# Value projections of a hybrid decoder step: the two weight halves of a chunk in one 512-column matmul, its sums brought out by two engines

**Profile.** How to read it: one execution, slowest core, us unless ns; L and a number is a source line. 1 busy time by engine, 2 the same in 40 slices (tenths; PEclk the granted TensorE clock), 3 DMA queues, 4 the chain that set the end, 5 groups by cost and what they waited for, 6 DMA issues and landing times.

```text
span 1177.8 us, 21827 instructions
## 1 busy us (share of the span) xinstructions
PE 1166.9 (99%) x9177; PEld 1110.2 (94%) x9177; DVE 757.5 (64%) x1396; ACT 393.0 (33%) x577; POOL 2.3 (0%) x7
## 2 busy tenths in 40 slices
PE   9999999999999999999999999999999999999997
PEld 8999999999999999999999999999999999999996
DVE  6855568675777655664664667777777764333678
ACT  6243232133443322333333223323333321112544
POOL 0000000000000000000000000000000000000000
PEclk9999999999999999999999999999999999999998
DMA  6342232422313366554443542122122133222232
GB/s 221 113 146 88 93 108 90 144 73 93 113 68 109 122 226 225 179 175 143 148 141 130 179 148 72 72 87 93 72 85 95 62 119 133 91 92 97 72 108 82
DMA packets 48962, 138.56 MB, mean 118 GB/s; under 512 B 5460, under 2 KB 25108, under 8 KB 39776
## 3 DMA queue, kind: packets, MB, share of 16 engines
q1 hardware_dynamic: 16392, 89.39, 21.8%
q10 hardware_dynamic: 32472, 47.77, 11.9%
HBM read 113.15 MB, written 23.81 MB: 116 GB/s over the span
## 4 chain that ended last, share of the span: by engine, by line
PE 94%; issue 2%; DVE 2%; ACT 1%; DMA 1%; ACTq 0%; POOL 0%; POOLq 0%; DVEq 0%
PE ps L782 33%; PE ps L810 10%; PE ps L808 6%; PE ps L811 6%; PE ps L809 6%; PE ps L911 6%; PE ps L788 6%; PE ps L812 5%; PE ps L917 3%; PE ps L829 2%; PE aux L1074 1%; DMA xT<-in_xT 1%; PE aux L1138 1%; PE aux L1034 1%; PE aux L1062 1%
## 5 line engine op out<-in xcount | busy, mean ns | idle before, releaser
L782 PE MATMUL ps<-apair,whi 128*128 128x288 f32 x1728 | 275.1, 298 | 0.6 <-ACT mq L2090 0.5
L782 PEld LDWEIGHTS ps<-apair,whi 128*128 128x128 f32 x1728 | 243.4, 189 | 4.8 <-issue 2.0
L1189 DVE TENSOR_TENSOR wlo<-wraw,whi 128x2048 fp32r<-128x2048 f32 (+1 forms) x82 | 176.1, 2147 | 74.8 <-ACT whi L1935 70.5
L1935 ACT ACTIVATE whi<-wraw 128x2048 fp32r<-128x2048 f32 (+1 forms) x87 | 156.4, 1797 | 106.9 <-PE ps L812 52.5
L810 PE MATMUL ps<-apair,whi 128*128 128x512 f32 x336 | 132.1, 393 | 0.0
L808 PE MATMUL ps<-apair,whi 128*128 128x320 f32 x336 | 105.0, 313 | 0.0
L811 PE MATMUL ps<-apair,wlo 128*128 128x320 f32 x336 | 104.2, 310 | 0.0
L809 PE MATMUL ps<-apair,whi 128*128 128x320 f32 x336 | 103.8, 309 | 0.0
L782 PE MATMUL ps<-apair,wlo 128*128 128x288 f32 x448 | 96.0, 296 | 0.0
L812 PE MATMUL ps<-apair,wlo 128*128 128x256 f32 x336 | 95.1, 283 | 0.0
L812 PEld LDWEIGHTS ps<-apair,wlo 128*128 128x128 f32 x336 | 63.2, 188 | 14.2
(11 more groups left out here) (415 smaller groups left out, 2090.6 us busy)
## 6 DMA issues: line engine op xcount, KB each, us to landing
wraw<-in_w_in SPq DMA_DIRECT2D x31, 1024.0 KB, 4.9
wraw<-in_w_up SPq DMA_DIRECT2D x21, 1024.0 KB, 4.9
gate_scratch<-stg ACTq DMA_DIRECT2D x32, 288.0 KB, 3.0
gt<-gate_scratch ACTq DMA_DIRECT2D x32, 288.0 KB, 2.9
wraw<-in_w_pgate SPq DMA_DIRECT2D x6, 1024.0 KB, 4.7
wraw<-in_w_down SPq DMA_DIRECT2D x8, 704.0 KB, 4.1
wraw<-in_w_down SPq DMA_DIRECT2D x8, 640.0 KB, 3.8
out_C_s<-st ACTq DMA_DIRECT2D x16, 256.0 KB, 3.0
```

What stands on the lines that cost most here:

```text
L782: mm = nc.tensor.matmul(ps[:, t % 2, a, 0:HALF], w, x(k)[:, a * HALF:(a + 1) * HALF], start=f, stop=e)
L1189: V.tensor_tensor(wlo[:, s, 0:n], wraw[:, s, 0:n], f32(whi[:, s, 0:n]), ALU.subtract)\
L1935: A.activation(whi[:, s, 0:n], wraw[:, s, 0:n], ACT.Copy).then_inc(split_hi, 1)
```

**Old kernel.**

| what | before |
|---|---|
| time, median of 3 | 1179.3 us |
| profiled execution | 1179.56 us, its span 1177.8 us |
| PE busy | 1166.9 us (99%) |
| PEld busy | 1110.2 us (94%) |
| DVE busy | 757.5 us (64%) |
| ACT busy | 393.0 us (33%) |
| chain that ended last, by engine | PE 94%, issue 2%, DVE 2%, ACT 1%, DMA 1% |
| of it, high-weight matmuls of the value stages (L911) | 6% |
| of it, low-weight matmuls of the value stages (L917) | 3% |
| granted clock | 0.997 |

**Computes.**

```python
a = rmsnorm(h, W['norm_mix_g'][i])          # 512 prompt tokens and 64 sample tokens, D_MODEL = 1024
z = a @ W['w_in'][i]
mq, mk, mv, mi, mf, mo, gq, gk, gv, glr, gg, ga, gb = jnp.split(z, SPLIT_IDX, axis=-1)
mv = mv.reshape(B, S, M_HEADS, M_DV)        # 4 heads of 256 columns
...
gv = gv.reshape(B, S, G_HEADS, G_DV)        # 4 heads of 256 columns
```

**Change tried.** For chunks 1, 2 and 3 of every value unit, `whi` and `wlo` (now two halves of one tensor `wpair`) are read as one moving operand of 2 x 256 columns: one matmul with ahi as the stationary operand puts ahi*whi in the left half of the PSUM bank and ahi*wlo in the right half, and a matmul of 256 columns adds alo*whi on the left. A tile is then 8 matmuls of 512 columns and 8 of 256. ScalarE scales the left half into the destination for each of these tiles; then VectorE adds the right half, scaled, in a second instruction, and only that frees the PSUM buffer. Chunk 0 keeps its three passes, and is brought out by ScalarE in `mv` and VectorE in `gv`; chunk 4 is unchanged. The order of `sched` is not changed.

```diff
--- before.py
+++ after.py
@@ -54,7 +54,8 @@
 NGT = 4
 WARM_PRODUCTS = 15
 IDLE_PRODUCTS = 7
-V_BY_VECTOR = {"mv": (1, 3), "gv": (0, 1, 3)}
+V_BY_VECTOR = {"mv": (), "gv": (0,)}
+V_IN_TWO = (1, 2, 3)
 UW = 2048
 NORM_MIX, NORM_M, NORM_G, NORM_FFN, NORM_PLE, NORM_OUT = range(6)
 PROMPT_LEVELS = [16, 8, 4, 2, 1, 64, 32]
@@ -307,8 +308,8 @@
         convst = put("convst", [P, FT, NB, 2])
         stat = put("stat", [P, 4, NC + 1])
         wraw = put("wraw", [P, 2, UW])
-        whi = put("whi", [P, 2, UW], F32R)
-        wlo = put("wlo", [P, 2, UW], F32R)
+        wpair = put("wpair", [P, 2, 2, UW], F32R)
+        whi, wlo = wpair[:, 0], wpair[:, 1]
         X = where[0]
         fm = [P, KT, T]
 
@@ -477,6 +478,7 @@
         r32_in = sem("r32_in")
         fm_ready = sem("fm_ready")
         v_ready = sem("v_ready")
+        v_first = sem("v_first")
         vlow_in = sem("vlow_in")
         p_pre = sem("p_pre")
         p_exp = sem("p_exp")
@@ -902,6 +904,15 @@
                         out = ps[:, t % 2, 0, 0:DV]
                         if n == NC:
                             pe.wait_ge(both_ready, 1)
+                        if n in V_IN_TWO:
+                            for k in range(KT):
+                                cols = slice(k * DV, (k + 1) * DV)
+                                nc.tensor.matmul(ps[:, t % 2, 0, :].rearrange("p (e c) -> p e c", e=2), ahi[:, k, t0:t0 + ln],
+                                                 wpair[:, :, w, cols], start=k == 0, stop=False)
+                                mm = nc.tensor.matmul(out, alo[:, k, t0:t0 + ln], whi[:, w, cols],
+                                                      start=False, stop=k == KT - 1)
+                            mm.then_inc(tile_ready, 1)
+                            continue
                         if n < NC:
                             passes = (ahi[:, :, t0:t0 + ln], alo[:, :, t0:t0 + ln]), (ahi[:, :, t0:t0 + ln],)
                         else:
@@ -1180,7 +1191,7 @@
             dve.wait_ge(init_done, 1)
 
             lv = 0
-            ng = {"gt": 0, "stg": 0, "tn": 0, "vs": 0, "wide": 0}
+            ng = {"gt": 0, "stg": 0, "tn": 0, "vs": 0, "wide": 0, "two": 0}
 
             def lo_part(u):
 
@@ -1533,6 +1544,15 @@
                     elif kind not in ("mv", "gv"):
                         if s[1]:
                             evac(kind, i, t)
+                    elif i[1] in V_IN_TWO:
+                        h, c = i
+                        ng["two"] += 1
+                        dve.wait_ge(v_first, ng["two"])
+                        dst = vm[:, c, h, 0:DV] if kind == "mv" else vg[:, c, h, :]
+                        V.scalar_tensor_tensor(dst, ps[:, t % 2, 0, DV:], rscol[:, c:c + 1], dst, ALU.mult, ALU.add)\
+                            .then_inc(tile_free[t % 2], 1)
+                        dve.wait_ge(tile_free[t % 2], t // 2 + 1)
+                        dve.sem_inc(v_ready, 1)
                     elif i[1] in V_BY_VECTOR[kind]:
                         h, c = i
                         if kind == "gv" and h == 0:
@@ -2067,7 +2087,7 @@
                             A.activation(vm[:, 0:NC, :, DV], ones[:, 0:NC * H]
                                          .rearrange("p (c h) -> p c h", h=H), ACT.Copy)
                             A.activation(vm[:, NC, 0:2, DV], ones[:, 0:2], ACT.Copy)
-                        if kind == "gv" and h == 0 and c == 2:
+                        if kind == "gv" and h == 0 and c == 1:
 
                             act.wait_ge(cp_out, 16)
                             act.wait_ge(aux_ready, job_at[("m1", NC - 1)] + 4)
@@ -2081,6 +2101,9 @@
                                          scale=rscol[TS:, NC:NC + 1]).then_inc(vlow_in, 1)
                             continue
                         dst = (vm if kind == "mv" else vg)[:, c, h, 0:DV]
+                        if c in V_IN_TWO:
+                            A.activation(dst, ps[:, tt % 2, 0, 0:DV], ACT.Copy, scale=rscol[:, c:c + 1]).then_inc(v_first, 1)
+                            continue
                         A.activation(dst, ps[:, tt % 2, 0, 0:DV], ACT.Copy, scale=rscol[:, c:c + 1])\
                             .then_inc(tile_free[tt % 2], 1)
                         act.wait_ge(tile_free[tt % 2], tt // 2 + 1)
```

**Outcome.** Run time went up by 0.59%.

The changed kernel takes 1186.39 us (median of 6 runs, 1185.38 to 1187.16) against 1179.34 us before (1179.1 to 1180.03, 6 runs): it is 7.05 us slower, a ratio of 1.0059 with a 95% interval of 1.0049 to 1.007. The profiled execution took 1185.75 us, its span 1184.0 us, against 1179.56 and 1177.8 before, so the two traces differ by 6.2 us. The mean granted clock of that execution was 0.997; the other five of the changed kernel show 0.995 or 0.996, and there is no trace of them.

A forecast was written before the change was run, and what follows sets the result against it. The prediction took TensorE to bound the kernel, with no idle time worth naming in both value stages. Its terms, -2 + 2.6 + 1.2 + 0.8 + 0.5, gave about +3 us: 1182.5 us, range 1179.2 to 1186.5.

The forecast's parts named there:

- The saving: All 24 paired value tiles: merging two 256-column matmuls into one of 512 gives back 0.01 us a pair, about 2 us.
- The waits in the third gv unit: Third gv unit: chunk 3 waits about 2.6 us for chunk 1's buffer; the next unit's first tile about 1.2 us more.
- The wait in the first gv unit: First gv unit: ScalarE issues a DMA until 228.79, chunk 3's two steps end late, the next tile waits some 0.8 us.
- The mv stage: mv, at a place like those in gv, behind the logarithm of the decays: may cost half a microsecond.
- The way to the other side: Value stages: engines' queues shift enough that buffers come free in time; only the saving stays, and the time is 1177.3 us.

**Why the prediction was right in direction and too small in size.**

**The main cause.** The kernel became 7.05 us slower (1179.34 to 1186.39 us) because a PSUM buffer of a value tile is now free only after ScalarE's copy and VectorE's add, one after the other, and both engines work through their programs in order. At three places of the gv stage one of the two steps stood behind other work, and TensorE, which had no gap there, waited 2.1 + 2.6 + 1.1 us. In the mv stage it waited about 1 us more, also for VectorE. With only the order of the entries at the three gv places moved, and no instruction taken out, the kernel took 1178.87 us. The two steps without the merging took 1187.41 us, the merging without the second step 1177.96 us.

The forecast was +3 us, a time of 1182.5 us in a range of 1179.2 to 1186.5. The measured median lies 0.11 us inside the upper end, and three of the six executions lie above it; that it fell inside is luck. What the sum had too small is told below, term by term.

The Trainium skill's page "PSUM — Partial Sum Buffer", section "Engine vs sequencer instructions", says that the queues of ScalarE and VectorE are strictly first in, first out. The trace agrees: in the changed kernel a copy whose tile was ready at about 250.9 us started at 255.25, straight behind the exponentials.

**The saving: right in kind, too large.** The forecast took 0.24 us for two matmuls of 256 columns and 0.23 for one of 512, from the up-projection, hence 2 us in all; that difference of 0.01 us is no larger than the last digit of its rows. Measured with the merging alone it is 1.37 us, 0.057 us for each of 24 tiles. In the gv stage a step of one 512-column and one 256-column matmul takes 0.353 us (the eight of one tile start at 247.89, 248.24, 248.60 up to 250.36), against 3 x 0.12 = 0.36 before. The columns are the same, and only the spacing of one instruction is saved.

The Trainium skill's page "TensorE: Matmul & The Clock Gate", section "Back-to-back issue gap", gives N / 2.4 + 2.5 ns as the gap of a single, isolated matmul at the warm clock; as an estimate from that page the merge would save about 2.5 ns a pair, 0.5 us in 192 pairs. The runs show more, 1.37 us, and 120 ns for 256 columns where that formula gives 109.

**The waits in the third gv unit: right.** The forecast had 2.6 us ahead of chunk 3, for ScalarE's copy of chunk 1 behind the decay's exponentials, and 1.2 us ahead of the next unit, for VectorE's last add behind the decay products. The trace has 2.6 and 1.1. With ScalarE's copy alone moved ahead of the exponentials the first of them is gone and the kernel took 1183.95 us, 2.44 us less.

**The wait in the first gv unit: the term that was mis-sized.** The forecast had 0.8 us, for ScalarE's copy of chunk 3 behind DMA issues that ended at 228.79 before. It measured 2.1 us, because the issues moved too. Chunk 1's copy, also behind DMA issues, came late, so VectorE's low half began at 222.94 instead of 221.48. VectorE then had a new add for chunk 2 ahead of the state update, and the update began at 225.77 instead of 224.18. The stores wait for that update, and their issues ended at about 230.5. The forecast laid the new step on the old timetable; but each delayed step sets the start of the next engine's, and two such delays in a row came to 1.7 us. The waiting tile itself would have started some 0.4 us later than before (its predecessor ended near 229.6), so the wait grew by 1.3 us.

**The mv stage: right that there was a small loss, wrong about the place.** The forecast had half a microsecond behind the logarithm of the decays. The trace has no wait behind the logarithm; its waits come to 1.0 us, at two other places, so that the forecast was near is luck. It has about 0.4 us (idle time of the weight loads, `PEld ps L922 <- DVE vm L1552: 0.4, 1, 0.4`; the list of TensorE's matmuls leaves it out) where chunk 2's add stands behind VectorE's low half (begun at 93.17, 2.29 us long), and 0.6 us ahead of an attention step that is not a value tile at all: it waits for VectorE's state update, which the new adds pushed back. Net of the saving, that stage lost 0.63 us. The chain of the changed kernel in that stage (start, us, what):

```profile
93.17 2.29 DVE wpair L1200
95.47 0.41 DVE vm L1552
...
126.88 0.41 DVE vm L1552
...
127.42 1.67 DVE st L1898 x4
...
129.14 0.33 PE aux L1020
```

**What no term had: the start after a wait, and the clock.** The first 16 matmuls behind the waits took 2.15 and 2.14 us, where the same 16 take 1.92 us in an unbroken stream. The first step of chunk 3 took 0.45 us instead of 0.35, and in mv 8 matmuls took 1.21 instead of 0.95 and the first transpose of the attention step 0.33 instead of 0.11. Together that is 0.23 + 0.22 + 0.10 + 0.26 + 0.22 = 1.0 us. The account of the two traces is then: 5.8 us of waits in gv, 1.0 in mv, 1.0 for the starts, less 1.4 for the merging, 6.4 us, against the 6.2 us by which the spans differ.

The medians differ by 7.05 us, some 0.9 more than the traces. In the changed kernel's trace the granted clock stayed at 1.00 behind the waits. In the trace with the two steps and no merging it fell to 0.50 behind two of them, and in the one with ScalarE's copy moved behind one; there 16 matmuls took 3.48 and 3.42 us instead of 2.15, about 1.5 us lost a fall. The five executions of the changed kernel without a trace have a lower mean clock (0.995 to 0.996) than the traced one (0.997), which fits such falls; that they make up the rest is not shown.

**The way to the other side.** It said that the queues might shift so that the buffers came free in time, at 1177.3 us. They did not shift by themselves; with the three places reordered by hand the kernel took 1178.87 us, which cannot be told from the time before.

**What to carry to other kernels.**

Before a buffer's release is split over two engines, look at what stands ahead of each new step in that engine's program, tile by tile: the room is that of one tile (here 2.8 us with two buffers), and a table load with its exponentials, a row of DMA issues or a 2.3 us subtraction eats most of it. Price such a change as a new timetable, since a late step of one engine also delays the work on which the other engine's next step waits. Here a merge of matmuls that left the columns as they were saved only 1.37 us in 192 pairs, and it paid only while the way out of PSUM stayed as short as it was.

**What was not expected of the hardware.**

TensorE does not start at full pace after a wait, though the granted clock stays at 1.00 (2.4 GHz): 16 matmuls of 256 columns took 2.14 to 2.15 us behind a wait and 1.92 us in a stream, some 0.2 us a stop. The idle time is not needed for this: in the kernel before, the first 16 of the gv stage, straight behind the small matmuls of the state update and with no wait, took 2.11 us.

The granted clock can fall behind a wait of 2 us, and need not. With the two steps and no merging TensorE stood for 1.9 us and later for 2.5 us; about 0.3 us and 1.4 us after it went on, while it was busy, the clock fell to 0.50 (1.2 GHz) and stayed there for some 3 us. In the trace of the changed kernel, waits of 2.1 and 2.6 us at the same places left it at 1.00. What decides it stays open.

A merged matmul of 512 columns read from two places (high and low weights) was followed by the next after 0.23 to 0.24 us, about as in the up-projection, where 512 columns of the input took 0.23 us; the split operand had no price that shows.
